# Loading each cached page of keys and values to 64 partitions with 4 KB rows, two pages to a pair of tiles

**Trace summary.** The page is one execution under the profiler, slowest core; times in us unless marked ns, Lnnn a source line. Parts: engine busy times, 40 slices in busy tenths (PEclk is TensorE's granted clock), DMA queues, the critical chain, the costliest instruction groups (busy, mean ns, idle before and its releaser), DMA issues.

```text
span 826.3 us, 12476 instructions
## 1 busy us (share of the span) xinstructions
PE 642.1 (78%) x4123; PEld 435.9 (53%) x4123; DVE 291.2 (35%) x916; ACT 160.0 (19%) x336; POOL 138.6 (17%) x224
## 2 busy tenths in 40 slices
PE   5899999839888763799988857766987788876740
PEld 3677667525555442576667526445765455534420
DVE  2202211473334221537747341332126443333214
ACT  2123101111212111111125321211113121222100
POOL 0000000022323220131114001420000223222212
PEclk9999959968999997599999986976998799999995
DMA  9964400426999994970019563973923399999933
GB/s 349 288 229 175 137 23 1 153 72 235 369 369 314 371 360 147 402 304 0 1 52 367 179 212 128 337 268 152 349 81 132 118 370 374 324 374 366 361 127 123
DMA packets 114729, 187.77 MB, mean 227 GB/s; under 512 B 11996, under 2 KB 82190, under 8 KB 114694
## 3 DMA queue, kind: packets, MB, share of 16 engines
q1 hardware_dynamic: 103174, 158.71, 55.4%
q0 software_dynamic: 11520, 28.60, 9.5%
HBM read 182.95 MB, written 13.76 MB: 238 GB/s over the span
## 4 chain that ended last, share of the span: by engine, by line
PE 61%; DMA 15%; DVE 10%; issue 5%; SPq 5%; ACT 3%; DVEq 0%; POOLq 0%; ACTq 0%
PE PS L1005 24%; PE PS L1090 12%; DMA ew_in<-in_moe_w_up 10%; PE PS L1108 5%; PE PS L996 3%; PE PS L1301 2%; DMA half_a<-in_cache_k 2%; DMA zT<-y_rows 2%; SPq L292 2%; SPq L305 2%; PE PS L1176 1%; PE PS L1265 1%; PE PS L1021 1%; SPq L294 1%; PE PS L1061 1%
## 5 line engine op out<-in xcount | busy, mean ns | idle before, releaser
L1090 PE MATMUL PS<-ew_in,zT 128*64 128x256 f32 x832 | 99.8, 394 | 21.9 <-DMA ew_in<-in_moe_w_up 18.7
L1005 PE MATMUL PS<-hT,half_a 128*128 128x288 f32 x384 | 98.1, 414 | 4.0 <-DVE hT L678 3.1
L1090 PEld LDWEIGHTS PS<-ew_in,zT 128*64 128x64 f32 x832 | 67.4, 142 | 62.4 <-issue 43.7
L1005 PEld LDWEIGHTS PS<-hT,half_a 128*128 128x128 f32 x384 | 73.2, 193 | 27.8 <-issue 3.7
L848 DVE SCALAR_TENSOR_TENSOR zT<-PS,slot_gates,zT 64x256 f32<-64x256 f32 x34 | 16.5, 485 | 163.6 <-ACT zT L580 159.1
L1005 PE MATMUL PS<-hT,half_b 128*128 128x288 f32 x256 | 66.9, 421 | 3.3 <-DVE hT L678 3.3
L1108 PE MATMUL PS<-ew_down,zT 128*64 128x512 f32 x208 | 50.4, 601 | 17.3 <-issue 17.3
L492 POOL DMA_INDIRECT y_rows<-zT,out_idx x34 | 34.3, 1010 | 155.7 <-ACT zT L583 155.7
L1005 PEld LDWEIGHTS PS<-hT,half_b 128*128 128x128 f32 x256 | 50.1, 197 | 19.5 <-issue 3.7
L1265 PE MATMUL PS<-cst,half_a 128*128 128x128 f32 x256 | 40.3, 308 | 17.7 <-DMA half_a<-in_cache_k 10.2
L1265 PEld LDWEIGHTS PS<-cst,half_a 128*128 128x128 f32 x256 | 32.1, 157 | 33.3 <-issue 15.5
(11 more groups left out here) (234 smaller groups left out, 892.5 us busy)
## 6 DMA issues: line engine op xcount, KB each, us to landing
ew_in<-in_moe_w_gate SPq DMA_DIRECT2D x26, 1024.0 KB
ew_in<-in_moe_w_up SPq DMA_DIRECT2D x26, 1024.0 KB
ew_down<-in_moe_w_down SPq DMA_DIRECT2D x26, 1024.0 KB, 12.4
half_a<-in_cache_k SPq DMA_DIRECT2D x64, 256.0 KB, 4.0
ew_in<-in_cache_v POOLq DMA_DIRECT2D x32, 256.0 KB, 6.8
half_b<-in_cache_v POOLq DMA_DIRECT2D x32, 256.0 KB, 5.6
half_a<-in_a_w_in SPq DMA_DIRECT2D x1, 4096.0 KB, 15.2
half_b<-in_a_w_in SPq DMA_DIRECT2D x1, 4096.0 KB, 25.3
```

The source lines that it names most:

```text
L1005: mm = pe.matmul(PS[:, bank, 0:T], w[:, k, col:col + P], src[:, k, :], start=(k == 0), stop=(k == KT - 1))
L1090: mm = pe.matmul(PS[f * SLOT:(f + 1) * SLOT, 2 + u, 0:EF], x_slotsT[:, u, k % 4, k // 4, :], w_in[u][:, k, f, :], start=(k == 0), stop=(k ...
```

**Old kernel.**

| what | value |
|---|---|
| time, median of 3 runs | 823.73 us (822.8 to 826.88) |
| span of the profiled execution | 826.3 us |
| PE busy | 642.1 us (78%) |
| DVE, ACT, POOL busy | 291.2, 160.0, 138.6 us |
| mean DMA rate | 227 GB/s |
| share of the chain that ended last: PE, DMA, DVE | 61%, 15%, 10% |
| of it, DMA half_a<-in_cache_k | 2% |
| key pages, transfers | 64 of 256.0 KB, 4.0 us to landing |
| value pages, transfers | 32 of 256.0 KB to ew_in (6.8 us), 32 to half_b (5.6 us) |

**Computes.**

```python
past_k = cache_k[j][page_table].reshape(bs, past_len, N_KV_HEADS, HEAD_DIM)
past_v = cache_v[j][page_table].reshape(bs, past_len, N_KV_HEADS, HEAD_DIM)
...
gate = jnp.einsum('bqkgd,bnkd->bqkgn', qg, k_mean).reshape(B, qb, N_HEADS, nb)   # k_mean: over blocks of 256 keys
...
_, sel = lax.top_k(gate, n_sel)                                                  # 3 past blocks of 4
...
s = jnp.einsum('bqhd,bqhjkd->bqhjk', qc * scale, gk).astype(jnp.float32)
s = jnp.where(mask, s, NEG_INF)
p = jax.nn.softmax(s.reshape(B, qb, N_HEADS, -1), axis=-1).reshape(s.shape)
return jnp.einsum('bqhjk,bqhjkd->bqhd', p.astype(gv.dtype), gv)
```

**Modification.** Each page's transfer now writes 64 partitions. Even pages go to partitions 0 to 63 and odd pages to 64 to 127. A partition receives two neighbouring key rows of the page, 4 KB that are contiguous in memory, and they lie in the two tiles of the pair (page j and page j+1). So the two pages of a block share two tiles, and each tile has 64 keys of either page. SLOT is 64. Keys and values go through the same function and get the same order. Number, bytes, queue, waits and semaphores of the transfers stay as they are.

```diff
@@ def sequence(eng, b, dst, src, s, free=None)
                 at = [eng.value_load(pages[0:1, bass.ds(b * NPAGE + j, 1)], min_val=0, max_val=NPOOL - 1) for j in pp]
                 for j, page in zip(pp, at):
-                    eng.dma_start(dst[:, j:j + 1, :], src[bass.ds(page, 1)].rearrange("a p n -> p a n")).then_inc(s[part], 16)
+                    rows = slice(j % 2 * SLOT, (j % 2 + 1) * SLOT)
+                    eng.dma_start(dst[rows, j - j % 2:j - j % 2 + 2, :].rearrange("p s n -> p (s n)"),
+                                  src[bass.ds(page, 1)].rearrange("a (p s) n -> p (a s n)", s=2)).then_inc(s[part], 16)
```

**After the run.** The kernel now needs 1.7% more time.

The changed kernel took 837.97 us (median of 4 runs, 834.98 to 841.58) against 823.55 us before (4 runs, 822.8 to 826.88). The ratio is 1.0172, 95% interval 1.0127 to 1.0217: slower by 1.7%, or 14.4 us; 2% is still inside the interval.

A forecast was written before the change was run, and what follows sets the result against it. The prediction took page loads in the cached attention, with TensorE waiting on full DMA engines, as the bound. About +6 us in the first group and +11 in the second made +17: 841 us, range 818 to 860.

The forecast's parts named there:

- The rate: Cached attention: page loads writing 64 partitions run near 213 GB/s, the low rate of y_rows loads to 32 partitions.
- The second group of sequences: Cached attention, second four sequences: keys sharing with values take about 10 us per half against 6.9, four halves, about +11.
- a lower clock: TensorE's waits in the cached attention: a clock below full, 0.80 already, counted as within the range.
- The even share: Second group of four sequences: keys get half of 213 GB/s beside the values, about 10 us for each half.
- The first group: Cached attention, first four sequences: 1 MB takes 4.9 us alone at 213 GB/s; last halves trail the transposes, about +6.
- The other side: Cached attention page loads: opposite halves overlap fully, 4 KB rows reach 388 to 395 GB/s; 820 us; faster given 0.2.
- the second term: Second four sequences of the cached attention: four key halves at about 10 us each against 6.9, about +11.
- The values' tail: End of the value loads in the cached attention: counted as within the range, with no size of its own.

**Why the prediction was right, with one term put down to the wrong cause.**

**The main cause.** The change makes the kernel 14.4 us slower mainly because page loads to 64 neighbouring partitions run at about 60% of the rate; about 2 us of it is a dearer issue of each load. With both streams in flight and the DMA engines full, the rate fell from 388 to 235 GB/s. Moving the same 64 rows of 4 KB to every second partition instead, with nothing else changed, gave 412 GB/s and 820.8 us (ratio 0.9965 to before); keeping the block of 64 with rows of 2 KB left it at 249 GB/s and 843.7 us.

**The rate.** The prediction took 213 GB/s from a stretch in which loads to 32 partitions were in flight, and said that page loads would run near it. They ran at 232 to 235. This step held. The Trainium skill, SBUF — State Buffer, section Door 1, states that partitions 0 to 63 reach 8 of the 16 ports and partitions 64 to 127 the other 8. Its mapping gives every second partition all 16; the 412 GB/s of that run agrees. The same page of the Trainium skill, section "Can I just issue two DMAs to hit both halves?", says that two transfers at once, one to each half, gain only 6% over one; the 235 GB/s of loads that alternate between halves, near the 213 of the loads to 32 partitions, agrees.

**The second group of sequences, predicted +11 us.** The prediction shared the lower rate evenly between keys and values, which gave about 10 us for each 1 MB half of keys (its sum is a little off: four halves of about 10 us against 6.9 give +12, not +11). They came 9.3 us apart, and the group took 52.8 us instead of 41.0, +11.8. Of that, 10.4 us is the delay of the four late halves. The other 1.4 passed after the last half had landed, in transposes and scores that took 7.0 us at a mean granted clock of 0.56 instead of 5.6 us at 0.71; the prediction had named a lower clock and left it within the range, at nothing in the sum. The even share was right because both queues had packets of 4 KB: they moved 1.99 and 2.00 MB in the same 17 us. It was luck in part: the prediction did not ask how the share is made. In these runs the engines gave the two queues equal numbers of packets while both had work. With only the values changed, the keys, in packets of 2 KB, got 1.57 MB against 2.81 (861 packets each), and that kernel took 839.3 us although no key load had been touched. With only the keys changed it took 833.6. The Trainium skill, DMA: Bandwidth & Descriptors, section SWDGE vs HWDGE vs iDMA, says that the two kinds of queue feed different queues inside a DMA engine, between which it takes turns; the 861 packets of each agree.

**The first group, predicted +6 us: the step that missed.** The prediction put it down to the rate, 4.9 us for a half that nothing else competes with. The group took 3.0 us more, half of that, and mostly for another reason. An issue of a key load on the SyncE queue takes 0.47 us instead of 0.33, so the queue, which has the next issues to make as soon as it has made the last, needs 5.39 us for a half instead of 4.83. At that pace 1 MB in 5.39 us is 195 GB/s, and the stretch from 470 to 485 us did run at 197 GB/s with the DMA engines 0.79 busy: the issues set the pace, not the rate. From the first to the last key issue of the group passed 18.55 us instead of 16.48, which is 2.1 us; the last load then took 5.45 us to land instead of 4.22, which is the 1.2 us that the slow layout costs; a few tenths went the other way in the work that follows.

Two other runs bear on it. With only the values changed, an issue of a key load stayed at 0.333 us, the issues took 16.47 us, and the group took 32.6 us against 32.3 before. With every second partition the last load landed in 3.02 us, and the group still took 34.8 us; of its 2.4 us more, 1.5 is one single issue that took 1.93 us, so this run alone would make the dearer issue look larger than it is.

**The other side.** The prediction's way to be faster was that loads to opposite halves overlap fully and the longer rows gain a little. Loads to opposite halves do not overlap fully: 235 GB/s. The second part is borne out as far as a run can tell: with the 4 KB rows on every second partition the second group went at 412 instead of 388 GB/s and took 35.4 us instead of 41.0; no run gives 4 KB rows to all 128 partitions, so how much of that is the row length is not shown. The dearer issue takes part of it back in the first group, and what is left is a ratio of 0.9965 (0.9932 to 0.9997).

**The sum.** +3.0 in the first group and +11.8 in the second make 14.8 us, against 14.4 measured and 17 predicted; the forecast was near because the second term held, and the first, twice too large, is small. The values' tail cost nothing: no product with the values waited for a load. Not settled is why an issue became dearer. It was 0.333 us with 128 partitions, 0.469 with a block of 64 and rows of 4 KB, 0.475 with every second partition, and 0.598 with 64 partitions and two rows of 2 KB on each. A transfer of half the rows cost more to issue; no run here separates the shapes further.

**What to carry to other kernels.**

When a load is reshaped to have longer rows, look at which partitions one transfer writes before counting rows: the same bytes on every second partition ran at 412 GB/s and on a block of 64 at 235. Where the SyncE and the GpSimd queue competed on full engines, the one with the smaller packets got the smaller part, so enlarging the packets of the stream that nobody waits for can slow the one that everybody waits for (839.3 us with only the values changed). And read the issue time of the reshaped transfer: in a stage that the issuing queue paces, 0.14 us on each of four issues is a delay for every half.

**What was unexpected of the hardware.**

- An issue on the SyncE queue took 0.333, 0.469, 0.475 or 0.598 us, by the shape of the same 256 KB transfer.
- The GpSimd queue's packets of a value load are larger than the SyncE queue's of a key load of the same shape. With 2 KB rows and 64 partitions, 824 packets of the first moved 2.72 MB and 819 of the second 1.49 MB.
- The time that the GpSimd queue needs for four value issues did not change (about 4.5 us) when a transfer had half as many rows of twice the length, 2.29 us busy before and 2.26 after, though the same change made an issue on the SyncE queue 0.14 us dearer.
